# Depthwise convolution on TensorE: from four taps of 32 channels to eight taps of 16 channels for even and odd tokens

### What is the reference?

```python
# x (16, 2048, 1024) float32; one layer
h = layer_norm(x, ln0_g, ln0_b)
z = h @ w_in                                    # 1024 x 10240
cv, cg, q, k, v, g, ga, gb = split(z)
u = cv * sigmoid(cg)
u = causal_depthwise_conv(u, conv_dw_w, conv_dw_b)      # 31 taps, 1024 channels
u = silu(layer_norm(u, conv_ln_g, conv_ln_b))           # over the 1024 channels
y_conv = u @ w_conv_o + b_conv_o
r = head_group_norm(chunk_retention(rotary(q), rotary(k), v))
y_ret = (silu(g) * r) @ w_ret_o
mix = sigmoid(ga + b0) * y_conv + sigmoid(gb + b1) * y_ret
h = layer_norm(ALPHA * h + mix @ w_out, ln1_g, ln1_b)
a_gate, a_val = split(causal_depthwise_conv(h @ w_ffn_up, ffn_dw_w, ffn_dw_b))   # 3 taps
f = (silu(a_gate) * a_val) @ w_ffn_down                 # hidden 2816
e = (p @ w_ple) * sigmoid(h @ w_ple_gate + b_ple_gate)
out = layer_norm(ALPHA * h + f + e, ln2_g, ln2_b)
```

### Which lines change?

Each product now has 8 taps x 16 channels on its 128 rows, and its 32 weight columns are 2 phases (even and odd token) x 16 channels, so that 256 columns of pairs of tokens give 512 tokens. U is kept with even and odd tokens apart. The convolution's result has 16 channels x 2 phases on 32 partitions and two groups of 16 channels side by side in the free dimension. Its bias and norm parameters are packed accordingly, the mean is taken with a matrix that joins partitions of one phase, and after SiLU 16 DMAs per block turn the result back to channels on partitions, with even tokens in columns 0 to 255 and odd ones behind (BAM to BA). Shift copies: 64 in place of 32 a block. In block 0 GpSimd issues 40 of them and ScalarE 24, all after the last gated tile; before, GpSimd issued two lots of 16, the first after the fourth tile.

```diff
+def _mixed(v):
+    a = np.asarray(v, np.float32).reshape(8, 4, 2, 16).transpose(1, 3, 0, 2)
+    return np.stack([a, a], axis=1).reshape(128, 16)
+
+def _conv_taps(cw):
+    z = np.zeros((1, 1024), np.float32)
+    w = np.concatenate([z, cw, z])
+    j = np.arange(8)[:, None, None]
+    g = np.arange(4)[None, :, None]
+    p = np.arange(2)[None, None, :]
+    a = w[8 * g + j - p + 1].reshape(8, 4, 2, 8, 8, 16)
+    return np.ascontiguousarray(a.transpose(0, 5, 3, 4, 1, 2).reshape(128, 512))
...
-        URA = RET[:, 11264:11264 + 8640].rearrange("p (s g t) -> p s g t", s=4, g=4)
-        URB = XFS[:, 0:8640].rearrange("p (s g t) -> p s g t", s=4, g=4)
+        UR = RX[:, 11264:11264 + 17152].rearrange("p (f g t) -> p f g t", f=8, g=8)
+        BAM = XFS[:, 2048:6144].rearrange("p (f g t) -> p f g t", f=8, g=2)
...
             def conv(b):
...
-                    for kq in range(8):
-                        for g in range(4):
-                            ins = pe.matmul(bk[32 * g:32 * g + 32, :], lhsT=W[:, (f % 2) * 32 + g * 8 + kq, :],
-                                            rhs=UR[f // 4][:, f % 4, g, 4 * kq:4 * kq + 512], start=kq == 0, stop=kq == 7)
+                    for gg in range(2):
+                        for kq in range(4):
+                            for q in range(4):
+                                g = 2 * q + gg
+                                ins = pe.matmul(bk[32 * q:32 * q + 32, 256 * gg:256 * gg + 256], lhsT=W[:, (f % 2) * 32 + g * 4 + kq, :],
+                                                rhs=UR[:, f, g, 4 * kq:4 * kq + 256], start=kq == 0, stop=kq == 3)
...
             def conv_stats(b):
...
-                        pe.matmul(bk[:], lhsT=ONB[:], rhs=X, start=True, stop=True).then_inc(P.full_sem(key), 1)
+                        for gg in range(2):
+                            ins = pe.matmul(bk[:, 0:256], lhsT=ONB, rhs=X[:, 256 * gg:256 * gg + 256], start=gg == 0, stop=gg == 1)
+                        ins.then_inc(P.full_sem(key), 1)
...
                     if m == 0:
-                        pe.wait_ge(c_silu, 8 * (b + 1))
+                        pe.wait_ge(ba_here, 256 * (b + 1))
...
+        def ur_rows(i):
+            g, j = i // 8, i % 8
+            lo = j // 2
+            return UR[16 * j:16 * j + 16, :, g, :], U[16 * g:16 * g + 16, :, j % 2, lo:lo + 268]
...
-                act.activation(out=Y32[:, f, :], in_=bank(key)[:], func=AF.Identity, bias=pc("cdb", f)).then_inc(c_y, 1)
+                for gg in range(2):
+                    hs = slice(256 * gg, 256 * gg + 256)
+                    ins = act.activation(out=Y32[:, f, hs], in_=bank(key)[:, hs], func=AF.Identity, bias=pc("cdb", 2 * f + gg))
+                ins.then_inc(c_y, 1)
...
+            act.wait_ge(cw_made, 4)
+            act.wait_ge(*cast_done(6))
+            act.wait_ge(*P.freed(("cv", 0, 7)))
+            for i in range(40, 64):
+                act.dma_start(out=ur_rows(i)[0], in_=ur_rows(i)[1]).then_inc(ur1_here, 16)
...
-                stt(U[:, f, 30:542], FC[:, f % 4, :], 1.0, bank(key)[:], ALU.add, ALU.mult).then_inc(P.free_sem(key), 1)
+                stt(U[:, f, :, 15:271], FC[:, f % 4, :].rearrange("p (t s) -> p s t", s=2), 1.0,
+                    bank(key)[:].rearrange("p (t s) -> p s t", s=2), ALU.add, ALU.mult).then_inc(P.free_sem(key), 1)
...
-                if half == 0:
-                    pool.wait_ge(*cast_done(6))
-                pool.wait_ge(*P.freed(("cv", 0, 3 + 4 * half)))
-                for k in range(16):
-                    g, tap = k // 4, k % 4
-                    pool.dma_start(out=UR[half][32 * tap:32 * tap + 32, :, g, :],
-                                   in_=U[32 * g:32 * g + 32, 4 * half:4 * half + 4, tap:tap + 540]).then_inc(ur0_here[half], 16)
+            pool.wait_ge(halo_u, 1)
+            pool.wait_ge(cw_made, 4)
+            pool.wait_ge(*cast_done(6))
+            pool.wait_ge(*P.freed(("cv", 0, 7)))
+            for i in range(40):
+                pool.dma_start(out=ur_rows(i)[0], in_=ur_rows(i)[1]).then_inc(ur0_here, 16)
...
+            def conv_turn(b, i):
+                if i == 0:
+                    sp.wait_ge(c_silu, 8 * (b + 1))
+                q, gg, ph = i // 4, i // 2 % 2, i % 2
+                r0, r1 = 32 * q + 16 * gg, 32 * q + 16 * ph
+                sp.dma_start(out=BA[r0:r0 + 16, :, 256 * ph:256 * ph + 256], in_=BAM[r1:r1 + 16, :, gg, :]).then_inc(ba_here, 16)
...
-                if name[0] in ("ug", "uv") and name[1] >= 3 and b + 1 < nblk:
-                    k = 2 * (name[1] - 3) + (name[0] == "uv")
-                    for i in range(2 * k, 2 * k + 2):
+                if name[0] in ("ug", "uv") and name[1] >= 2 and b + 1 < nblk:
+                    k = 2 * (name[1] - 2) + (name[0] == "uv")
+                    for i in range(64 * k // 18, 64 * (k + 1) // 18):
                         shift_copy(b + 1, i)
+                turns = [("v", 2, 0), ("v", 2, 1), ("g", 2, 0), ("g", 2, 1)] if b == 0 else [("v", 0, 1), ("g", 0, 0), ("g", 0, 1), ("q", 1)]
+                if name in turns:
+                    for i in range(4 * turns.index(name), 4 * turns.index(name) + 4):
+                        conv_turn(b, i)
```

More of the change, by code:

```diff
@@ L101, in _pcol @@
     PCOLS[name] = (sum(v[1] for v in PCOLS.values()), n)
-for _n, _w in [("bg", 16), ("cdw", 256), ("cdb", 8), ("clg", 8), ("clb", 8), ("bco", 8), ("gng", 16),
+for _n, _w in [("bg", 16), ("cdb", 16), ("clg", 16), ("clb", 16), ("bco", 8), ("gng", 16),
                ("fdw", 44 * 3), ("fdb", 44), ("zs", 8), ("epsx", 8), ("invf", 1), ("eps", 1), ("halfpi", 1)]:
@@ L111, in _vec, with _ident @@
     return np.ascontiguousarray(np.asarray(v, np.float32).reshape(-1, 128).T)
+def _mixed(v):
[9 more added lines that the diff above has]
+    return np.ascontiguousarray(a.transpose(0, 5, 3, 4, 1, 2).reshape(128, 512))
+def _ident():
+    e = np.eye(128, dtype=np.float32)
+    ph = (np.arange(128) // 16) % 2
+    m = (ph[:, None] == ph[None, :]).astype(np.float32) / 1024
+    return np.ascontiguousarray(np.concatenate([e, m], axis=1))
 def _consts():
@@ L146, in _pack_params @@
     put("bg", _vec(np.asarray(inp["b_gate"][0]).reshape(-1)))
[L147 to L152, removed]
+    put("cdb", _mixed(inp["conv_dw_b"][0]))
+    put("clg", _mixed(inp["conv_ln_g"][0]))
+    put("clb", _mixed(inp["conv_ln_b"][0]))
     put("bco", _vec(inp["b_conv_o"][0]))
@@ L236, in build_nc @@
         MK = sb("MK", [128, H, 256], F32)
-        IDB = sb("IDB", [128, 128], BF16)
-        ID4 = sb("ID4", [128, 32], BF16)
-        ONB = sb("ONB", [128, 128], BF16)
+        IDT = sb("IDT", [128, 256], BF16)
+        ID16 = sb("ID16", [128, 16], BF16)
         NEGH = sb("NEGH", [128, 2], F32)
@@ L261, in build_nc @@
         PS = [ps("PS%d" % i, [128, 512], F32) for i in range(8)]
[L263 to L266, removed]
+        IDB, ONB = IDT[:, 0:128], IDT[:, 128:256]
+        RET, XFS = RX[:, 0:23296], RX[:, 23296:33536]
+        SBF = XFS[:, 0:2048].rearrange("p (s d e) -> p s d e", s=2, d=2)
+        XB = XFS[:, 2048:6144].rearrange("p (t c) -> p t c", t=4)
+        BAM = XFS[:, 2048:6144].rearrange("p (f g t) -> p f g t", f=8, g=2)
+        FC = XFS[:, 6144:10240].bitcast(F32).rearrange("p (s t) -> p s t", s=4)
+        U = UM[:].rearrange("p (f s i) -> p f s i", f=8, s=2)
+        UA = UM[:].rearrange("p (a i) -> p a i", a=16)
         MIX = UM[:, 0:4096].rearrange("p (f t) -> p f t", f=8)
@@ L305, in build_nc @@
         CWB = FRB.rearrange("p (n c) -> p n c", c=32)
+        CWS = FRB.rearrange("p (n c) -> p n c", c=16)
+        MEAN, RSTD = ST[:, 0, 0:256], ST[:, 1, 0:256]
         ZH = ZHT[:, :].rearrange("p (c t) -> p c t", c=44)
@@ L358, in build_nc @@
         cg_made, halo_u = sem("cg_tanh"), sem("halo_u")
-        ur0_here = [sem("ur0_here%d" % i) for i in range(2)]
-        ur_here = [sem("ur_here%d" % i) for i in range(2)]
+        ur0_here, ur1_here, ur_here, ba_here = sem("ur0_here"), sem("ur1_here"), sem("ur_here"), sem("conv_out_turned")
         ys_made, qs_made = sem("conv_y_sum"), sem("conv_square_sum")
@@ L554, in conv_stats @@
                     for f in range(8):
-                        ins = pe.matmul(bk[:], lhsT=ONB[:], rhs=X[:, f, :], start=f == 0, stop=f == 7)
+                        for gg in range(2):
+                            ins = pe.matmul(bk[:, 0:256], lhsT=ONB, rhs=X[:, f, 256 * gg:256 * gg + 256], start=f + gg == 0, stop=f + gg == 8)
                     ins.then_inc(P.full_sem(key), 1)
@@ L653, in _ @@
             pe.wait_ge(c_id, 16)
-            pe.wait_ge(ones_made, 1)
             xt(0)
@@ L856, in conv_out @@
                         act.wait_ge(h_gone[tt], 16)
-                act.activation(out=SQS[b == 0][:, f, :], in_=bank(key)[:], func=AF.Square, bias=pc("cdb", f)).then_inc(P.free_sem(key), 1)
+                for gg in range(2):
+                    hs = slice(256 * gg, 256 * gg + 256)
```

(48 more changed lines are left out.)

58 lines of the change are left out of this document (31 added, 27 removed).

### What did one profiled run look like?

One profiled execution on the slowest core, in us unless ns is written; L12 is line 12 of the kernel. 1 busy time (PEld: TensorE's weight loads), 2 busy tenths in 40 slices (PEclk: granted clock), 3 DMA queues, 4 the chain that ended last, 5 costly groups with the idle time before them and its releaser, 6 DMA issues.

```text
span 3177.6 us, 51362 instructions; the slowest of 8 cores (3150.0 to 3177.6 us)
## 1 busy us (share of the span) xinstructions
PE 2955.5 (93%) x15435; PEld 1365.5 (43%) x15710; DVE 1934.2 (61%) x3113; ACT 1352.0 (43%) x2045; POOL 1272.6 (40%) x1354
## 2 busy tenths in 40 slices
PE   4698777899999999999999999999999999999888
PEld 2243333344444444444444444444444444444343
DVE  4353655663776557754677647765586646774486
ACT  3585246543453425443253424534253433534151
POOL 6134224163344533365242634455333743434141
PEclk9799889999999999999999999999999999999989
DMA  9899999856655769476674867567684875656543
GB/s 280 276 330 311 297 308 299 271 184 206 194 162 187 205 211 219 156 221 202 194 196 154 221 208 206 172 176 201 205 227 160 216 209 184 177 183 170 184 135 128
DMA packets 270621, 669.29 MB, mean 211 GB/s; under 512 B 99984, under 2 KB 130704, under 8 KB 258192
## 3 DMA queue, kind: packets, MB, share of 16 engines
q1 hardware_dynamic: 232368, 535.16, 57.4%
q0 software_dynamic: 24304, 81.01, 8.0%
q10 hardware_dynamic: 13680, 49.81, 4.0%
HBM read 528.29 MB, written 85.46 MB: 193 GB/s over the span
## 4 chain that ended last, share of the span: by engine, by line
PE 71%; DMA 11%; DVE 6%; POOL 5%; issue 4%; ACT 2%; SPq 0%; ACTq 0%; DVEq 0%; POOLq 0%
PE PS L472 34%; PE PS L570 10%; PE PS L777 7%; PE PS L698 5%; POOL T L1546 3%; PE PS L713 3%; PE PS L536 3%; DMA Y<-weights 3%; PE PS L740 2%; DMA WR<-weights_bf 2%; DMA RET<-weights 1%; ACT WR L810 1%; PE PS L623 1%; DMA SF<-weights 1%; PE PS L604 1%
## 5 line engine op out<-in xcount | busy, mean ns | idle before, releaser
L472 PE MATMUL PS<-BA,WR 128*128 128x512 bf16 x3256 | 741.0, 384 | 36.6 <-DVE FR L1117 25.6
L472 PE MATMUL PS<-BB,WR 128*128 128x512 bf16 x3012 | 691.4, 382 | 27.4 <-DMA WR<-weights_bf 9.4
L1117 DVE SCALAR_TENSOR_TENSOR FR<-PS,PAR,FR 128x511 f32<-128x511 f32 x704 | 507.9, 746 | 71.4 <-ACT ZHT L1071 33.7
L472 PEld LDWEIGHTS PS<-BA,WR 128*128 128x128 bf16 x3328 | 328.1, 99 | 439.8 <-issue 59.6
L472 PEld LDWEIGHTS PS<-BB,WR 128*128 128x128 bf16 x3072 | 299.8, 98 | 381.7 <-issue 36.0
L570 PE MATMUL PS<-WR,BB 128*128 128x512 bf16 x1997 | 448.3, 381 | 7.8 <-DVE XFS L1114 2.7
L1546 POOL TENSOR_TENSOR RET<-FR 128x512 bf16<-128x512 f32 x176 | 226.3, 1286 | 491.9 <-ACT FR L1058 491.9
L1068 ACT ACTIVATE FR<-PS,PAR 128x512 f32<-128x512 f32 x352 | 272.7, 778 | 239.1 <-PE PS L472 209.6
L1546 POOL TENSOR_TENSOR RET<-XFS 128x512 bf16<-128x512 f32 x128 | 160.0, 1269 | 449.5 <-DVE XFS L1114 448.1
L777 PE MATMUL PS<-WR,RET 128*128 128x512 bf16 x1290 | 290.5, 383 | 20.1 <-DVE ST L1114 11.4
L570 PEld LDWEIGHTS PS<-WR,BB 128*128 128x128 bf16 x2048 | 200.3, 98 | 249.4 <-issue 13.6
(11 more groups left out here) (154 smaller groups left out, 3623.9 us busy)
## 6 DMA issues: line engine op xcount, KB each, us to landing
WR<-weights_bf SPq DMA_DIRECT2D x651, 512.0 KB, 4.7
weights_bf<-WR ACTq DMA_DIRECT2D x95, 512.0 KB, 10.5
Y<-weights SPq DMA_DIRECT2D x32, 1024.0 KB, 10.0
RET<-weights SPq DMA_DIRECT2D x29, 1024.0 KB, 12.4
h_kept<-T POOLq DMA_DIRECT2D x32, 512.0 KB, 4.5
T<-h_kept SPq DMA_DIRECT2D x32, 512.0 KB, 7.9
GV<-rowvecs POOLq DMA_DIRECT2D x31, 512.0 KB, 8.9
RET<-UM SPq DMA_DIRECT2D x112, 135.0 KB, 6.0
```

The source lines that it names most:

```text
L472: ins = pe.matmul(out, lhsT=W[:, kt, cols], rhs=X[:, kt, :], start=kt == 0, stop=kt == 7)
L1117: return dve.scalar_tensor_tensor(out=out, in0=in0, scalar=scalar, in1=in1, op0=op0, op1=op1)
```

### How fast was the old version?

| | before |
|---|---|
| time, median of 3 runs | 3203.65 us (3172.32 to 3695.36) |
| profiled execution | 3179.21 us, span 3177.6 us |
| spans of the 8 cores | 3150.0 to 3177.6 us |
| PE busy | 2955.5 us, 93% |
| DVE busy | 1934.2 us, 61% |
| ACT busy | 1352.0 us, 43% |
| POOL busy | 1272.6 us, 40% |
| DMA | 270621 packets, 669.29 MB, mean 211 GB/s |

### What did the forecast say?

TensorE, busy for 93% of the span, was taken as the bound. At most 11 us gained in the blocks, against perhaps 1 us for slower sums and a few us for shift copies, made about -5 us: 3175 us, range 3135 to 3225.

### Did it help?

Change in run time: +1.5%.

| | before | after |
|---|---|---|
| time, median | 3203.65 us (5 runs) | 3225.36 us (5 runs) |
| ratio | 1 | 1.0148, 95% interval 1.0112 to 1.0184 |
| profiled execution, spans of the 8 cores | 3150.0 to 3177.6 us | 3191.3 to 3210.6 us |
| PE busy | 2955.5 us | 2927.2 us |
| DMA packets | 270621 | 324658 |

The change made the kernel about 47 us slower (0.0148 x 3172 us, the lowest time of before).

The account below looks back on a forecast made before the run.

Parts of the forecast that it names:

- The convolution halves or stays; at most 49 us: Convolution on TensorE: 13.93 us a block becomes 7.0 us by columns or stays 13.9 us; at most 49 us over seven blocks.
- Hardly any of it arrives, as TensorE then waits for GpSimd's sums: Statistics after the convolution: ending 7 us earlier, TensorE waits about 5 us for GpSimd's sums; a block gains 1.8 us at most.
- The 11 us of gain forecast for the blocks: Statistics of six blocks: 1.8 us gained in each at most, 11 us in all; block one is held by weight staging.
- slowed by the shift in time: GpSimd's sums: VectorE's gating starts earlier and overlaps them, some took 1.72 us in place of 1.25; may eat 1 us.
- Doubled shift copies in the up projection cost a few us in all: Up projection: 64 half-size copies, 0.6 us issue each, two after a weight load every 3.5 us; a few us in all.
- The strongest opposite case: Feed-forward product: 536-byte pieces cost as much as 1080, weights or copies some 10 us late in seven blocks; 3250 us.
- Sixteen turning copies are hidden behind the retention heads: After the convolution in each block: the 16 copies turning its result are hidden behind the retention heads, with no cost counted.
- At the start all copies wait for the last gate, but the shift copies are issued by two engines; I count that as zero: Start of block 0: shift copies wait for the last gate but two engines issue them; counted as zero.

### Why was the prediction wrong?

The forecast was 3175 us with a gain of some 5 us; the kernel became about 47 us slower. The main cause is the start of block 0. The convolution needs 64 shifted copies of its input before its first product, twice as many as before, each of 16 partitions, and all issued after the last gated tile into DMA queues that weight staging keeps full. TensorE waited 61.18 us for them, and the first statistics (the products that take the mean and mean square of the convolution's result) came 22.8 us late, of 40.6 us at the last down projection. Eight successive copies read the same 16 partitions; with only their order changed the statistics came 9.5 us sooner and the ratio fell from 1.0148 to 1.0085 (intervals 1.0112 to 1.0184 and 1.0058 to 1.0112). The Trainium skill, page "SBUF — State Buffer", section "Door 1: The DMA port swizzle", says that DMA reaches the partitions through ports, that partitions 0 to 15 lie on 4 of 16 and 0 to 31 on 8. The traces agree in kind: 536 to 540-byte pieces in equal number had landed at 124 us with 16 partitions a copy, at 115 us with 16 a copy but others read each time, and at 110 us with 32 a copy. That ports are the reason is not shown by them.

The second cause is the turning of the convolution's result in blocks 0 and 1: with it left out there, 10.7 us came back.

**The convolution halves or stays; at most 49 us.** Right, and it halves: 13.93 us became 7.34 us, near the 7.0 us that half as many columns would need.

**Hardly any of it arrives, as TensorE then waits for GpSimd's sums.** Right in mechanism, with sizes off. The forecast was a wait of about 5 us; it is 2.92 us, and waits for ScalarE's copies take 2.1 us more. These copies are now 32 operations of 256 columns and took about 11.8 us (2793.90 to 2805.7) where 16 of 512 took 9.4 us (2758.52 to 2767.97), which the prediction did not count. The 11 us of gain forecast for the blocks (1.8 us each at most) did not come: the statistics came 1.0 us sooner, 25.9 in place of 26.9 us behind the convolution's start, but the down projection lies 33.0 us behind it, against 32.9 us, as VectorE's gate work ends last there. With the sums cut from sixteen operations to four, that distance fell by 2.0 us, to 31.0 us, of the 3 us of the wait, and the down projection waited 2.68 us for VectorE. The sums themselves were not slowed by the shift in time: two of the sixteen took 1.72 to 1.74 us in both kernels.

**Doubled shift copies in the up projection cost a few us in all.** Right. The share of the DMA engines rose to 1.10 and TensorE lost 1.0 and 1.2 us in two stretches of 10 us, yet the five blocks from the convolution for block 2 to that for block 7 took 1836.1 us in both kernels. A piece of 536 bytes took 47.7 ns and one of 1080 bytes 78.7 ns on core 0 (means over all copies by SyncE), so half the bytes cost 61% of the time. The strongest opposite case, in which both cost the same and seven blocks lose 10 us each, did not happen; the measured time lies nearer to its 3250 us than to the forecast by another cause.

**"Sixteen turning copies are hidden behind the retention heads."** In blocks 2 to 7 nothing is lost, so nothing shows against it there. It is wrong for blocks 0 and 1, where SyncE also issues the loads of the weight staging, with four issues of the turn ahead of each: leaving the turning out there gave back 10.7 us. The rows behind the prediction came from a late block.

**"At the start all copies wait for the last gate, but the shift copies are issued by two engines; I count that as zero."** This is the step that failed: a term put at nothing that measured 22.8 us at the first statistics. It priced the issue, and issue was not the limit. With GpSimd issuing all 64 nothing was won (the convolution started at 134.9 us, not 124.1). The Trainium skill has this on the page "DMA: Bandwidth & Descriptors", section "Issuing engines are not separate DMA queues": DMAs of all issuers run on the same 16 engines. The traces agree: from 80 to 100 us the share was 1.04 with ScalarE issuing 24 of the copies and 1.02 with GpSimd issuing all. The same count and size of copies, held as long but of 32 partitions each, in the kernel before cost 8.1 us at the first statistics; the changed kernel lost 22.8 us, and 9.5 us of the 14.7 us between them came back with the order. The rest of 5 us is not settled; two other kernels with the same start lost 25.8 us there, so one stage mark scatters by 3 us.

So the 40.6 us between the two traces are 22.8 us at the start, 10.7 us from turning in blocks 0 and 1, and 7.1 us left over, which the late start seems to gather on its way. That last part is argued from a likeness: with the new start alone, the kernel before went from 8.1 us late at the first statistics to 15.5 us at the last down projection, and with the turning left out in blocks 0 and 1 the changed kernel still lost 6.6 us more between the out projection of retention in block 0 and the end.

### What carries over to other kernels?

A transfer's price in a stretch where the DMA engines are full is its engine time, not its issue time; look at the share and the GB/s of that very stretch, and give it to another issuer only if the issue is what ends last. When a layout is cut finer over partitions, let successive copies go to different partitions; the order alone was worth 13 us of 3220 here by the stage marks and 20 us by the ratios. And price a change in the first blocks apart from the steady ones: this change was neutral in blocks 2 to 7 and lost 40 of its 41 us in blocks 0 and 1, while the gain in the steady blocks was stopped by GpSimd's sums, ScalarE's copies and VectorE's gates, one behind the other.

### What was not expected of the hardware?

- A DMA share of 1.04 stood for 211 GB/s in the changed kernel, and one of 1.01 for 377 GB/s in the kernel before, at the same stage on one core each: a full share does not tell how many bytes move.
- GpSimd's copies of the same bytes took 360 to 376 ns a packet of 4288 bytes when eight in a row read the same 16 partitions, and 225 to 238 ns when each read others.
- With its pieces halved from 1080 to 540 bytes, GpSimd's copies took 241 to 255 ns a packet of 4320 bytes, and 243 to 266 ns before.
- ScalarE's DMA issues took 2.4 us each (24 in 57.49 us) while the queues were full; GpSimd's took 0.53 us each in the same stretch, and their landing came 28.6 us after the issue (median) when it issued all 64. The wait shows in one case in the issue and in the other in the landing.
- 256 products of 128 x 32 weights and 256 columns ran at 28.7 ns each (7.34 us), four strips side by side, half the 54.4 ns of those of 512 columns: weight loads of 32 columns did not hold them up.
- TensorE's granted clock fell behind the wait of 2.9 us for the sums in 30 of 48 cases; in the one shown it read 0.50 from 2815 to 2818 us, and ten products took 3.65 us in place of 2.16 us. With the sums cut short, and the wait gone, it fell in none of 48.
